# Sliding attention with the exponentiated bias multiplied on VectorE and with stationary blocks of exponentials; the latent attention's projections placed by another plan

### What does this kernel compute?

```python
s = jnp.einsum('bnqhgd,bnkhd->bnhgqk', qb, kb).astype(jnp.float32) * (SWA_HEAD ** -0.5)
...
s = s + bias.astype(jnp.float32)
...
s = jnp.where(mask[None, :, None, None], s, -jnp.inf)
...
p = jax.nn.softmax(jnp.concatenate([s, sink], axis=-1), axis=-1)[..., :-1]
out = jnp.einsum('bnhgqk,bnkhd->bnqhgd', p.astype(vb.dtype), vb)
```

### Which lines change?

Sliding attention: the bias with its mask is flipped once, by eight matmuls, and its exponential is kept in SBUF as bf16. In a round ScalarE takes two exponentials of 1024 columns of the bare scores, and VectorE multiplies each by the exponentiated bias. The values take blocks of 128 x 128 exponentials as stationary operand and 65 moving columns, 64 of the values and one of ones, so the sums come with them and queries lie on partitions. VectorE adds the sink, takes the reciprocal and scales; TensorE turns the result by four matmuls with the identity, and VectorE copies it out. The copies of the projections between go from VectorE to ScalarE. The turn runs one round behind the values.

Latent attention: `latent_plan` has other constants and conditions; each ada fill is split in two halves of two blocks, with given places; the ring of weight buffers is loaded in another order, with the piece for the sliding keys and values in a buffer of its own.

```diff
-    adas = [(begin[(h, 3)] + LAG, ("ada", 4 + h)) for h in range(8)]
+    adas = [((50, 60, 120, 135, 190, 205, 240, 250)[h], ("ada", 4 + h, jj)) for h in range(8) for jj in range(2)]
...
+    def spare(k):
+        if not builds:
+            return 99
+        need = builds[0][0]
+        return begin[(2 * need[0], need[1])] - k - 2.2 * sum(1 for x in builds if x[0] == need)
+
+    def score_cost(k):
+        return sum(0.00042 * x[2] + (0.056 if x[4] is not None else 0.0) for x in units[k][4])
...
-        dve = max(dve, pe) + dc
-        free[bank] = dve
+        dve = max(dve, pe + 0.25) + dc
+        free[bank] = dve + 0.15
...
-            w = sum(x[2] for x in units[k][4])
             if k >= 3:
-                pe = max(pe, exp_end[k - 3])
-            pe += 0.00043 * w + 0.06 * sum(1 for x in units[k][4] if x[4] is not None)
-            act = max(act, pe + 0.1) + 0.075 + 0.00086 * w
+                pe = max(pe, exp_end[k - 3] + 0.1)
+            pe += score_cost(k)
+            act = max(act, pe + 0.3) + 0.34 + 0.0006 * sum(x[2] for x in units[k][4])
...
-            nxt = exp_end[k] - 0.75 if k < NU else pe + 2.0
+            nxt = exp_end[k] - score_cost(k + 1) - 0.4 if k < NU - 1 else pe + 2.0
             bank = 1 - units[m][0] % 2
             rest = sum(1 for x in units[m:m + 16] if x[:2] == units[m][:2])
-            if turns and turns[0][0] <= pe + 0.2:
+            if turns and turns[0][0] <= pe:
                 pc, dc, use = 0.25, 0.7, turns[0][1]
                 src = turns
-            elif adas and adas[0][0] <= k:
-                pc, dc, use = 0.8, 0.2, adas[0][1]
+            elif adas and adas[0][0] <= k and spare(k) > 4:
+                pc, dc, use = 0.42, 0.1, adas[0][1]
                 src = adas
             elif builds and units[m][0] // 2 + 1 >= builds[0][0][0]:
                 pc, dc, use = builds[0][1:]
                 src = builds
+            elif adas and adas[0][0] <= k:
+                pc, dc, use = 0.42, 0.1, adas[0][1]
+                src = adas
             else:
                 break
-            if pc > nxt - pe or max(free[bank], dve) > pe + 0.3 or rest < 2 or pc + dc > rest:
+            if pc > nxt - pe or free[bank] > pe + 0.6 or rest < 2 or pc + dc - 0.4 > 0.9 * rest:
                 break
...
-        PI_ADA = [None] * 4 + [add_piece([([8, 512], 0, kc_src(adaw_d, 512 * i, 512 * i + 512))]) for i in range(4, 12)]
-        PI_QS = [add_piece([([8, 512], 0, kc_src(win_d, 448, 960))]), None]
+        def ada_piece(i):
+            return add_piece([([8, 512], 0, kc_src(adaw_d, 512 * i, 512 * i + 512))])
+        PI_ADA = [None] * 4 + [ada_piece(4), ada_piece(5)]
         PI_KV = add_piece([([8, 256], 0, kc_src(win_d, 1472, 1728))])
-        PI_QS[1] = add_piece([([8, 512], 0, kc_src(win_d, 960, 1472))])
+        PI_ADA += [ada_piece(i) for i in range(6, 12)]
+        PI_QS = [add_piece([([8, 512], 0, kc_src(win_d, 448 + 512 * i, 960 + 512 * i))]) for i in range(2)]
...
-        RING_FF = [FF0 % 3, 3, 4, 5, 6, (FF0 + 1) % 3, (FF0 + 2) % 3]
-        slot_of = [i % 3 if i < FF0 else RING_FF[(i - FF0) % 7] for i in range(len(pieces))]
+        RING_LATENT = [0, 1, 2, 0, 1, 0, 1, 0, 1, 0, 1]
+        RING_MIX = [0, 2, 1]
+        RING_FF = [2, 3, 4, 5, 6, 1, 0]
+        slot_of = RING_LATENT + [RING_MIX[(i - 11) % 3] if i < FF0 else RING_FF[(i - FF0) % 7] for i in range(11, len(pieces))]
...
-            def ada_cols(i, w, pb):
-                for jj in range(4):
+            def ada_cols(i, w, pb, blocks=range(4)):
+                for jj in blocks:
...
+            def flip_bias(part):
+                sel, gg = part // 2, part % 2
+                for q in range(2):
+                    pb = 4 + 2 * (part % 2) + q
+                    if part >= 2:
+                        pe.wait_ge(*win_act.at(("ebias", part - 2)))
+                    else:
+                        pe.wait_ge(*(win_dve.at(("kh", q)) if part == 0 else win_act.at(("vh", q))))
+                    pe.wait_ge(*ld_anti.at(0))
+                    pe.wait_ge(*ld_bias.at(0))
+                    ins = mm(PS(pb)[:, :], lhsT=antiI, rhs=bias8[:, sel, 8 * gg + 4 * q:8 * gg + 4 * q + 4, :], start=True, stop=True)
+                ins.then_inc(*win_pe.mark(("flip", part)))
+
+            for part in range(4):
+                flip_bias(part)
+                qs_first(3, (1, 3, 0, 2)[part])
 
...
                 for sel in range(2):
                     kt = (kprev, ksT)[sel]
+                    if r > 0:
+                        pe.wait_ge(*win_act.at(("exp", r - 1, sel)))
                     for gg in range(2):
-                        pb = 2 * sel + gg
-                        if r > 0:
-                            pe.wait_ge(*win_act.at(("exp", r - 1, pb)))
                         rp = slice(64 * gg, 64 * gg + 64)
-                        mm(PS(pb)[:, :], lhsT=kt[rp, qc], rhs=qsT[half][rp, 0:4, qc], start=True, stop=False)
-                pe.wait_ge(*ld_anti.at(0))
-                pe.wait_ge(*ld_bias.at(0))
-                for sel in range(2):
-                    for gg in range(2):
-                        h0 = 8 * gg + 4 * half
-                        mm(PS(2 * sel + gg)[:, :], lhsT=antiI, rhs=bias8[:, sel, h0:h0 + 4, :], start=False,
-                           stop=True).then_inc(*win_pe.mark(("sc", r, 2 * sel + gg)))
+                        ins = mm(PS(2 * sel + gg)[:, :], lhsT=kt[rp, qc], rhs=qsT[half][rp, 0:4, qc], start=True, stop=True)
+                    ins.then_inc(*win_pe.mark(("sc", r, sel)))
 
             def win_values(r):
                 n = r % 16
-                ab = 4 + r % 2
-                pe.wait_ge(*(win_dve.at(("y", r - 2)) if r >= 2 else win_dve.at(("kh", r))))
+                if r >= 1:
+                    pe.wait_ge(*win_dve.at(("y", r - 1)))
+                else:
+                    pe.wait_ge(*win_act.at(("ebias", 2)))
+                pe.wait_ge(*win_pool.at("ones"))
                 for sel in range(2):
                     vt = (vprev, vs)[sel]
+                    pe.wait_ge(*win_dve.at(("mul", r, sel)))
                     for gg in range(2):
-                        pe.wait_ge(*win_act.at(("exp", r, 2 * sel + gg)))
-                        rp = slice(64 * gg, 64 * gg + 64)
-                        ins = mm(PS(ab)[rp, :], lhsT=vt[:, n, rp], rhs=Ps[4 * (r % 2) + 2 * sel + gg],
-                                 start=sel == 0, stop=sel == 1)
+                        for i in range(4):
+                            ins = mm(PS(4 + gg)[:, 65 * i:65 * i + 65], lhsT=Ps[r % 2][sel][:, 512 * gg + 128 * i:512 * gg + 128 * i + 128],
+                                     rhs=vt[:, n, 65 * gg:65 * gg + 65], start=sel == 0 and i == 0, stop=sel == 1 and i == 3)
                 ins.then_inc(*win_pe.mark(("val", r)))
-                pe.wait_ge(*(win_dve.at(("sum", r - 1)) if r >= 1 else win_act.at(("vh", 0))))
-                for sel in range(2):
-                    lhs1 = hones if (n == 0 and sel == 0) else ones_bf[:, 0:64]
-                    for gg in range(2):
-                        rp = slice(64 * gg, 64 * gg + 64)
-                        ins = mm(PS(6)[rp, :], lhsT=lhs1, rhs=Ps[4 * (r % 2) + 2 * sel + gg], start=sel == 0, stop=sel == 1)
-                ins.then_inc(*win_pe.mark(("one", r)))
+
+            def win_turn(r):
+                pe.wait_ge(*win_dve.at(("y", r)))
+                pe.wait_ge(*(win_dve.at(("yT", r - 1)) if r >= 1 else win_act.at(("ebias", 3))))
+                for i in range(4):
+                    ins = mm(PS(6)[:, 128 * i:128 * i + 128], lhsT=ys[r % 2][:, i, :, :], rhs=ident_bf, start=True, stop=True)
+                ins.then_inc(*win_pe.mark(("yT", r)))
 
             def between(r):
-                if r == 0:
-                    pe.wait_ge(*win_act.at(("vh", 1)))
-                else:
-                    pe.wait_ge(*win_dve.at(("btw", r - 1)))
+                pe.wait_ge(*win_act.at(("btw", r - 1) if r else ("ebias", 3)))
...
-            for r in range(33):
+            for r in range(34):
                 if r < 32:
                     win_scores(r)
                     between(r)
-                if r >= 1:
+                if 1 <= r <= 32:
                     win_values(r - 1)
+                if r >= 2:
+                    win_turn(r - 2)
...
+            def ebias_exp(part):
+                sel, gg = part // 2, part % 2
+                act.wait_ge(*win_pe.at(("flip", part)))
+                fn(out=ebias[:, sel, 8 * gg:8 * gg + 8, :], in_=psum_all[:, 2048 + 1024 * gg:3072 + 1024 * gg].rearrange(
+                    "p (a b) -> p a b", b=128), func=AF.Exp, scale=0.125).then_inc(*win_act.mark(("ebias", part)))
+
+            qs_copy(2, 0)
+            qs_copy(2, 2)
+            for part in range(4):
+                ebias_exp(part)
+                if part >= 2:
+                    qs_copy(3, 2 * part - 4)
+
+
+            for r in range(32):
+                for sel in range(2):
```

(148 more changed lines are left out.)

6 lines of the change are left out of this document (3 added, 3 removed).

### What does the profiler show before the change?

The page is one execution under the profiler, slowest core; times in us unless marked ns, Lnnn a source line. Parts: engine busy times, 40 slices in busy tenths (PEclk is TensorE's granted clock), DMA queues, the critical chain, the costliest instruction groups (busy, mean ns, idle before and its releaser), DMA issues.

```text
span 1323.8 us, 22766 instructions; the slowest of 8 cores (1317.5 to 1323.8 us)
## 1 busy us (share of the span) xinstructions
PE 1212.9 (92%) x8394; PEld 604.6 (46%) x8394; DVE 562.5 (42%) x875; ACT 637.6 (48%) x907; POOL 196.8 (15%) x173
## 2 busy tenths in 40 slices
PE   0479789888899999999899999999999999999997
PEld 0233456566566643333344444444444444444445
DVE  4176662645510134444422224654444443443357
ACT  1267788888899327776422224762013003102333
POOL 3000254410046020100433321010000000000000
PEclk9789799999999999999899999999999999999999
DMA  9992845130284214110552435187041214000015
GB/s 167 217 144 43 151 133 113 65 55 13 33 115 95 33 16 42 17 13 1 95 54 28 43 49 159 65 127 122 8 64 32 32 17 80 1 1 0 1 64 191
DMA packets 97514, 89.28 MB, mean 67 GB/s; under 512 B 37200, under 2 KB 83072, under 8 KB 97280
## 3 DMA queue, kind: packets, MB, share of 16 engines
q0 software_dynamic: 72640, 51.03, 28.7%
q1 hardware_dynamic: 24768, 36.81, 8.9%
HBM read 127.02 MB, written 8.41 MB: 102 GB/s over the span
## 4 chain that ended last, share of the span: by engine, by line
PE 79%; DVE 8%; issue 5%; DMA 3%; ACT 3%; another core or an unknown queue 1%; DVEq 0%; POOL 0%; ACTq 0%; SPq 0%; POOLq 0%
PE psb L964 17%; PE psb L983 16%; PE psb L903 6%; PE psb L675 5%; PE psb L911 4%; PE psb L785 4%; PE psb L936 4%; PE psb L459 2%; DMA arena<-xo 2%; PE psb L841 2%; PE psb L877 2%; DVE arena L1568 2%; PE psb L907 2%; PE psb L695 2%; PE psb L835 1%
## 5 line engine op out<-in xcount | busy, mean ns | idle before, releaser
L1186 ACT ACTIVATE arena<-psb 128x1024 bf16<-128x1024 f32 (+1 forms) x288 | 259.0, 1031 | 27.7 <-PE psb L675 16.8
L983 PE MATMUL psb<-arena 128*128 128x512 bf16 (+1 forms) x1088 | 222.5, 366 | 1.1 <-ACT arena L1287 1.1
L964 PE MATMUL psb<-arena 128*128 128x512 bf16 x1024 | 221.8, 379 | 0.0
L1287 ACT ACTIVATE arena<-psb 128x512 f32<-128x512 f32 x128 | 76.4, 597 | 300.6 <-PE psb L964 298.9
L675 PE MATMUL psb<-arena 128*128 128x512 bf16 (+3 forms) x640 | 177.1, 353 | 4.1
L983 PEld LDWEIGHTS psb<-arena 128*128 128x128 bf16 x1088 | 106.4, 98 | 116.4 <-issue 1.6
L964 PEld LDWEIGHTS psb<-arena 128*128 128x128 bf16 x1024 | 100.2, 98 | 120.8
L1760 DVE SCALAR_TENSOR_TENSOR arena<-psb,arena 128x512 f32<-128x512 f32 (+1 forms) x136 | 97.8, 719 | 111.3 <-PE psb L983 111.3
L1749 DVE TENSOR_TENSOR arena<-arena 128x512 bf16<-128x512 f32 x128 | 88.6, 692 | 130.1 <-ACT arena L1287 130.1
L695 PEld LDWEIGHTS psb<-arena 128*128 128x128 bf16 x2176 | 100.6, 98 | 54.8 <-issue 6.6
L695 PE MATMUL psb<-arena 128*128 128x65 bf16 x2176 | 113.2, 194 | 0.5 <-ACT arena L1186 0.5
(11 more groups left out here) (162 smaller groups left out, 1340.5 us busy)
## 6 DMA issues: line engine op xcount, KB each, us to landing
arena<-w_ff POOLq DMA_DIRECT2D x16, 1024.0 KB, 14.6
arena<-ada_w POOLq DMA_DIRECT2D x12, 1024.0 KB, 12.6
arena<-xo SPq DMA_DIRECT2D x16, 512.0 KB, 4.5
arena<-xo SPq DMA_DIRECT2D x4, 2048.0 KB, 8.3
out<-arena SPq DMA_DIRECT2D x12, 512.0 KB, 3.2
arena<-xo POOLq DMA_DIRECT2D x4, 1024.0 KB, 35.6
arena<-xs POOLq DMA_DIRECT2D x4, 1024.0 KB, 26.8
arena<-xs SPq DMA_DIRECT2D x8, 512.0 KB, 4.5
```

The source lines that it names most:

```text
L964: ins = mm(PS(ti % 4)[:, :], lhsT=w[:, kc, 128 * fl:128 * fl + 128], rhs=h2[:, kc, cols(g)], start=kc == 0, stop=kc == 7)
L983: ins = mm(PS(pb)[:, 0:w], lhsT=piece_view(i, [4, 1024])[:, kl % 4, 128 * m:128 * m + 128], rhs=u_[:, kl, c0:c0 + w], start=kl == 0, stop= ...
L1186: fn(out=dst, in_=src, func=AF.Exp, scale=SC_MLA).then_inc(*lat_exp.mark(k))
L1287: fn(out=rl_[ti % 2], in_=PS(ti % 4)[:, :], func=AF.Relu).then_inc(*ffn_act.mark(("relu", ti)))
```

### How long did it take before?

| what | value |
|---|---|
| measured time, median of 3 | 1325.41 us |
| profiled execution: its own time | 1325.69 us |
| its span on the slowest core | 1323.8 us |
| TensorE busy, of the span | 92% |
| VectorE / ScalarE busy, of the span | 42% / 48% |
| 200 to 400 us (latent attention): TensorE / ScalarE busy | 180.27 / 178.37 us |
| 130 to 437 us: ScalarE busy (57.44 + 87.50 + 90.87 + 36.72) | 272.53 of 307 us |
| 488.66 to 627.33 us (rounds): TensorE busy | 136.83 of 138.67 us |
| 488.66 to 627.33 us: VectorE / ScalarE busy | 57.40 / 100.35 us |

### Did it help?

The edit saved 4.3% of the run time.

The changed kernel takes 1268.23 us (1267.5 to 1269.08, 4 runs) against 1324.81 us before: a ratio of 0.9573, 95% interval 0.9556 to 0.9589. That is 57 us less, outside the forecast range of 1281 to 1305 us, on the faster side.

The account below looks back on a forecast made before the run. TensorE was taken to bound the sliding attention before the change, VectorE after it. About -29 us from the rounds and -4 from the latent stage, flip and tail cancelling, gave -33 us: 1292 us, range 1281 to 1305.

Parts of the forecast that it names:

- TensorE bounds the sliding attention before the change: Sliding attention, 488.7 to 633.8 us: waits run almost only through TensorE, 32 rounds of about 4.3 us each with gaps.
- TensorE needs 3.0 us a round after it: Sliding rounds after the change: scores 0.6, projection 1.73, values about 0.5, turn 0.2, together 3.0 us on TensorE.
- VectorE becomes the limit at 3.4 us a round: Sliding rounds: VectorE's work sums to 3.2 us, 3.4 with semaphores; 32 rounds save about 29 us.
- The modulation columns in halves give about 4 us back in the latent attention: Latent stage: halving the 0.94 us modulation block stops starving ScalarE's exponentials, about 4 us back.
- The latent attention gives back 4 of the 35 us in which ScalarE idles: Latent stage: ScalarE idles some 35 of 307 us, of which about 4 us was expected back.
- The flip of the bias costs 2 us and the shorter tail gives back 2: Around the sliding rounds: the flip before them adds about 2 us, the tail without logarithm and exponential returns 2.
- The other side, multiplies at one element per cycle: Sliding rounds: multiplies take about 1.2 us each, VectorE 4.5 a round, kernel ends at 1332 us; slower given 0.05.

### Why was the prediction wrong in size, though right in direction?

The kernel became 57 us faster, from 1324.81 to 1268.23 us; 33 us were forecast, with a range that ended at 1281. The main cause of the gain is the bias that left TensorE in the sliding attention: with the bias added by matmuls again in every round, and the multiply on VectorE gone, the kernel took 1301.95 us, 33.5 us more, and a round 4.16 us instead of 3.09. (Its matmuls stand in a costlier order than the old kernel's; by the old rows the bias is 0.97 us a round, 31 us.) The second cause is the place of the projections in the latent attention: with the old plan there the kernel took 1283.73 us, 15.6 us more. The forecast failed in two steps: it made VectorE the limit of the rounds at 3.4 us, and it priced the latent attention's new plan by its halved fills alone (a fill is a piece of other work, a projection, modulation columns or a turn, that the plan puts between scores and values).

**TensorE bounds the sliding attention before the change: right.** The old round of 4.3 us was a chain of TensorE's matmuls, and taking 0.97 us of bias out of it shortened it.

**TensorE needs 3.0 us a round after it: right.** It measured 3.09: scores 0.54, projection 1.83 (1.73 had been forecast), values 0.49, turn 0.23. The sixteen stationary blocks with 65 moving columns came out at 0.49 us, as the modulation columns (32 blocks in 0.94 us) had said.

**VectorE becomes the limit at 3.4 us a round: this term was mis-sized, and it was not the limit.** The durations were read rightly: 0.69 us for a bf16 multiply of 1024 columns, 0.69 for the scaling and for the copy. The Trainium skill, in "VectorE: DVE Perf Modes", "What auto-detection actually checks", says that the engine takes two elements at a time if all tensors are 16-bit with step one; 686 ns for 1024 columns agrees, beside 691 ns for the scaling's 512 with an fp32 source. But the durations were added up to 3.2 us, and 0.2 us of waits put on top. In the trace the records overlap: an instruction of 0.69 us lets the next one start after 0.60 to 0.61 us, which more than pays for the small sum and reciprocal, 0.57 us with their waits where 0.4 had been put. With half of each projection left out, so that TensorE no longer set the pace, VectorE's round was 2.98 us; with one more copy of 0.68 us on it, 3.57 us. So VectorE needs 2.98 and not 3.4 us, TensorE with 3.09 sets the round, and the 32 rounds gained 40 us where 29 were forecast: 11 of the 24 us that the forecast missed.

**The modulation columns in halves give about 4 us back in the latent attention: wrong.** With the fills whole again at nearly the same places the kernel took 1263.87 us, 4.6 us less; with the halves at their new places but the old constants of the plan 1288.44 us, 5 us more than with the old plan altogether. The halves cost time, 3 us in both comparisons by the mean of the eight cores. This step failed because it looked at the longest single block on the chain of waits and not at what the stage as a whole is short of.

**The latent attention gives back 4 of the 35 us in which ScalarE idles: this was the other mis-sized term.** The 4 us stood for the halved fills alone; the plan's other constants and conditions, which place the projections, were put at nothing without a reason, and they made the gain: with the old constants and everything else new the kernel is 20 us slower, and with the whole old plan 15.6 us. ScalarE's 288 exponentials were busy 259.0 of 286 us before and 255.7 of 272 us after, on the slowest core of each. So 10 us came out of the idle time that the forecast had named, and 3 us out of the busy time of the same exponentials. In the last 36 us of the stage 35 exponentials of 1024 columns, with a mean duration of 1216 ns, fill 33.4 us: the records overlap, and their mean is not the pace. The trace before shows the pace: 43 exponentials in 37 us, 0.86 us each, at the end of the stage, where hardly any projections remained, and 49 in 50 us, 1.02 us each, where they crowded. So TensorE set the pace in the crowded stretches and ScalarE at the end, and neither made up for the other. The new constants place the same projections otherwise, at most 9 to a run of 24 exponentials instead of 12; 55 to 57 exponentials then pass in 50 us with projections among them. With the old constants and everything else new the count is 47 to 50 again. This is the other 12 us that the forecast missed. The Trainium skill, in "ScalarE: Activation LUTs", "What ACT_TABLE_LOAD costs", says that activations that follow each other overlap by about 93 ns; the trace agrees that they overlap, and by more in this stretch (35 x 1216 ns in 33.4 us makes some 0.27 us each). What the new plan leaves is a dip after 350 us, where 48 exponentials pass in 50 us; three projections are forced in ahead of scores in this part of the plan (two when the modulation fills are whole), and one single wait there, behind two of them, costs ScalarE 3.5 us.

**The flip of the bias costs 2 us and the shorter tail gives back 2: right.** The stretch before the rounds grew by 1.9 us, and the tail shrank by 2.2 us.

**The other side, multiplies at one element per cycle:** it did not come; 1.2 us had been the price of one, 0.69 us was measured.

What stays open: which of the plan's constants makes the gain was not tried, only all of them together, and whether it is the evener spread or the better place within a run is not shown; from 250 to 300 us both kernels have 19 fills, and 50 exponentials became 57 on the same core. That TensorE is what such a stretch is short of is read from the trace: nearly all of its idle time there (5.4 us before, 3.2 after) is a wait at a fill for VectorE to empty a bank. Over the whole stage TensorE stood about 23 us at the fills before and 19 to 21 us after, so these waits alone are not the 15.6 us; the rest is argued from the paces. The new order of the weight buffers was not undone alone; with the old plan and the new order the kernel gained 41 us, and the terms of the sliding attention from the two traces make 40 to 41, which leaves it about 1 us by this sum.

### What carries over to other kernels?

Add up start-to-start distances, not mean durations: in a full queue the records overlap, and a stage where a duration stands for a pace seems bound by the wrong engine. Where two engines share a stage and one of them has extra work, count the other's instructions by equal stretches; uneven counts are a sign that the extra work may be placed better; here another placement was worth 15.6 us without one instruction less. Price every part of a change: the plan's constants, which had no price, gave the gain, and the halves, which had one, cost time. The busy share of TensorE was 92% before and after a gain of 4.3%. The Trainium skill says in "Perfetto Trace Analysis", "Identifying the Most-Contended Engine", that matmul busy time is not a good measure of how close a kernel is to its roofline; in this case the share did not move.

### What was not expected of the hardware?

- VectorE's record of 0.68 to 0.69 us is followed by the next instruction after 0.60 us in an unbroken run, and by 0.27 to 0.31 us from the start of a small sum or reciprocal of 0.16 to 0.20 us on which the next one depends.
- The eight matmuls of 512 columns between the rounds took 1.83 us in the changed kernel's chain and 1.73 us in the chain of the kernel with the bias matmuls, at a granted clock of 1.00 in both. In the first they follow the score matmuls of 64 rows, and their first weight load starts together with the first matmul (both at 517.92 us); in the second they follow bias matmuls of 128 rows, and the load starts 0.21 us ahead (519.11 and 519.32 us). In the kernel before, the four bias matmuls behind the scores take 0.97 us, and four matmuls of the same size in the gates' stage (L907) 0.86. That the late load is the reason is read from these rows; no run varies it.
